# Later start for the streamed modulation-weight pieces in the slot groups of a hybrid gMLP / mLSTM layer

**Trace summary.** One profiled execution on the slowest core, in us unless ns is written; L12 is line 12 of the kernel. 1 busy time (PEld: TensorE's weight loads), 2 busy tenths in 40 slices (PEclk: granted clock), 3 DMA queues, 4 the chain that ended last, 5 costly groups with the idle time before them and its releaser, 6 DMA issues.

```text
span 1182.8 us, 20778 instructions; the slowest of 8 cores (1168.0 to 1182.8 us)
## 1 busy us (share of the span) xinstructions
PE 1025.6 (87%) x6238; PEld 520.9 (44%) x6238; DVE 837.6 (71%) x1938; ACT 592.5 (50%) x1125; POOL 662.2 (56%) x645
## 2 busy tenths in 40 slices
PE   4789779889888999994488876999999999989995
PEld 0244446455444444443345543444444444434442
DVE  0137757768748788788788863888888888348657
ACT  0046545425326676678658887566565656200000
POOL 1466334504303878776746430888999964228554
PEclk9869989989989999995599998999999999999998
DMA  8988878845200101104349855677777773524332
GB/s 211 236 253 233 217 187 204 232 131 169 72 1 10 41 33 41 41 28 134 127 116 211 219 173 187 93 147 167 144 143 135 136 113 37 80 66 149 132 118 90
DMA packets 112495, 155.41 MB, mean 131 GB/s; under 512 B 52864, under 2 KB 61440, under 8 KB 112384
## 3 DMA queue, kind: packets, MB, share of 16 engines
q1 hardware_dynamic: 48368, 109.37, 29.1%
q0 software_dynamic: 51600, 23.06, 16.8%
q10 hardware_dynamic: 12416, 21.64, 6.7%
HBM read 145.63 MB, written 31.47 MB: 150 GB/s over the span
## 4 chain that ended last, share of the span: by engine, by line
PE 59%; DVE 12%; DMA 10%; issue 7%; ACT 7%; POOL 4%; DVEq 1%; ACTq 0%; SPq 0%; POOLq 0%
PE pball L991 25%; PE pball L1032 9%; PE pball L824 7%; DMA s_arena<-w_ada 4%; PE pball L831 4%; DMA s_Sb<-w_ada 4%; PE pball L734 3%; PE pball L720 3%; DMA g_s<-s_mod 2%; ACT s_arena L1280 2%; PE pball L958 2%; ACT s_arena L1239 2%; POOL s_arena L1977 1%; DVE s_arena L1494 1%; DVE s_arena L1492 1%
## 5 line engine op out<-in xcount | busy, mean ns | idle before, releaser
L991 PE MATMUL pball<-s_arena 128*128 128x512 bf16 x1344 | 293.4, 381 | 1.7 <-ACT s_arena L1280 1.7
L991 PEld LDWEIGHTS pball<-s_arena 128*128 128x128 bf16 x1344 | 132.1, 98 | 162.1 <-issue 5.9
L1899 POOL TENSOR_SCALAR s_arena<-s_arena,s_mod 128x512 bf16<-128x512 f32 (+1 forms) x136 | 109.2, 815 | 143.2 <-DMA s_arena<-xoT 83.7
L1032 PE MATMUL pball<-s_arena 128*128 128x512 bf16 x672 | 146.7, 381 | 5.3 <-DVE s_arena L1838 5.3
L1316 ACT ACTIVATE s_xt<-pball,s_fcb,s_fcw 128x512 f32<-128x512 f32 x112 | 86.9, 779 | 73.2 <-PE pball L991 73.1
L824 PE MATMUL pball<-s_arena 128*128 128x512 bf16 x512 | 116.5, 379 | 2.1 <-DVE s_arena L1649 2.1
L720 PE MATMUL pball<-s_arena 128*128 128x512 bf16 (+1 forms) x416 | 108.3, 388 | 6.6 <-DVE s_mod L1555 6.5
L734 PE MATMUL pball<-s_arena 128*128 128x512 bf16 x400 | 113.4, 395 | 0.1
L2020 POOL TENSOR_TENSOR s_arena<-s_xt 128x512 bf16<-128x512 f32 x56 | 71.7, 1280 | 72.7 <-ACT s_xt L1307 72.4
L1812 DVE SCALAR_TENSOR_TENSOR s_xt<-pball,s_fcw,s_xt 128x504 f32<-128x504 f32 x112 | 81.2, 735 | 42.4 <-ACT s_xt L1316 41.9
L1032 PEld LDWEIGHTS pball<-s_arena 128*128 128x128 bf16 x672 | 66.0, 98 | 85.7 <-issue 7.7
(11 more groups left out here) (289 smaller groups left out, 2060.0 us busy)
## 6 DMA issues: line engine op xcount, KB each, us to landing
x1s<-s_arena SPq DMA_DIRECT2D x32, 512.0 KB, 6.3
s_arena<-x1s SPq DMA_DIRECT2D x32, 512.0 KB, 7.3
s_arena<-xoT SPq DMA_DIRECT2D x6, 2048.0 KB, 12.5
s_arena<-xoT ACTq DMA_DIRECT2D x6, 2048.0 KB, 14.8
s_arena<-w_up POOLq DMA_DIRECT2D x42, 256.0 KB, 6.9
s_arena<-w_ada SPq DMA_DIRECT2D x4, 2048.0 KB, 27.5
s_arena<-w_ada SPq DMA_DIRECT2D x32, 256.0 KB, 6.7
s_arena<-xT ACTq DMA_DIRECT2D x4, 2048.0 KB, 14.6
```

The costliest lines, as they stand in the source:

```text
L991: mm = pe.matmul(PB[2 * ((u + 3) % 4) + w], lhsT=w_up[fc % NWU][:, w, k, :], rhs=h2T[:, k, g * 512:(g + 1) * 512], start=(k == 0), stop=(k ...
L1032: mm = pe.matmul(PB[b + hlf], lhsT=gT[fc][:, i * 128:(i + 1) * 128], rhs=w_dn[fc][:, hlf * 512:(hlf + 1) * 512], start=(fc == 0), stop=(fc ...
L1899: ins = pool.tensor_scalar(out=hTs[HB[sl]][:, k, g * W:(g + 1) * W], in0=xin[:, k, :], scalar1=mod[:, 8 + k, vec:vec + 1], scalar2=mod[:, ...
```

**Timings so far.**

| | before |
|---|---|
| median of 3 runs | 1173.98 us (1167.9 to 1181.54) |
| profiled execution | 1184.34 us, span of its slowest core 1182.8 us |
| PE busy | 1025.6 us (87%) |
| DVE busy | 837.6 us (71%) |
| ACT busy | 592.5 us (50%) |
| POOL busy | 662.2 us (56%) |
| granted TensorE clock of the core | 0.944 |
| DMA | 155.41 MB, mean 131 GB/s |

**Reference program.**

```python
mod_x = jnp.einsum('bd,de->be', jax.nn.silu(c), w_ada[l]) + b_ada[l]
sh1, sc1, g1, sh2, sc2, g2 = jnp.split(mod_x[:, None, :], 6, axis=-1)
...
pc_m = jnp.einsum('bld,dn->bln', hc, w_in[l][:, 2 * GMLP_W:])
_, _, ctx_state = mlstm_branch(pc_m, *mparams, zero_state(B))
hx = x * (1 + sc1) + sh1
px = jnp.einsum('bld,dn->bln', hx, w_in[l])
ya = gmlp_mix(px[..., :GMLP_W], px[..., GMLP_W:2 * GMLP_W], gmlp_ln_g[l], gmlp_ws[l], gmlp_bs[l])
hb, o_pre, _ = mlstm_branch(px[..., 2 * GMLP_W:], *mparams, ctx_state)
x = layer_norm(ALPHA * x + g1 * mixer_out(ya, hb, o_pre, mix_norm_g[l], w_out[l]), ln1_g[l], ln1_b[l])
f_x = conv_ffn(x * (1 + sc2) + sh2, w_up[l], ffn_conv_w[l], ffn_conv_b[l], w_down[l], rows)
x = layer_norm(ALPHA * x + g2 * f_x, ln2_g[l], ln2_b[l])
```

**Patch.** Before, groups 2 to 10 add five pieces each and group 11 the last three. After, groups 2 and 3 add none, groups 4, 5 and 6 add seven each, 7 to 10 six each, and 11 three. SyncE issues the first piece only after GpSimd has written the input of group 7 (`s_mdl` at 8), where it issued the first three between the x blocks of groups 4 and 5. The reductions of the finished blocks move accordingly, and the gate work of blocks 4 and 5 no longer waits for a reduction; that of block 6 waits for three instead of four.

```diff
--- before.py
+++ after.py
@@ -51,8 +51,9 @@
 NSLT = GT0[NG]
 NK0 = 4 * NG
 NM3 = 48
-M3 = {n: range(5 * (n - 2), min(5 * (n - 1), NM3)) for n in range(2, 12)}
-M3_MM = {(3, 3): 0, (6, 0): 1, (7, 0): 2, (8, 2): 3, (10, 0): 4, (11, 3): 5}
+M3_N = [7, 7, 7, 6, 6, 6, 6, 3]
+M3 = {4 + j: range(sum(M3_N[:j]), sum(M3_N[:j + 1])) for j in range(8)}
+M3_MM = {(6, 0): 0, (7, 0): 1, (8, 0): 2, (10, 0): 3, (11, 0): 4, (11, 3): 5}
 LOAD_AT = {(2, 2): 7, (3, 1): 8, (4, 0): 9, (4, 2): 10, (5, 2): 11, (6, 1): 12,
            (6, 3): 13, (7, 2): 14, (9, 2): 15, (9, 3): 16}
 HC = [4, 5, 6, 7, 0, 1, 2, 3]
@@ -429,11 +430,10 @@
 
         for n in range(1, 5):
             load_group(n)
-        for m in range(3):
-            mod3_dma(m)
         load_group(5)
         load_group(6)
-        for m in range(3, NM3):
+        sp.wait_ge(s_mdl, 8)
+        for m in range(NM3):
             mod3_dma(m)
 
         def store_ya(i):
@@ -616,8 +616,8 @@
             pe.wait_ge(s_mdl, B_LAST[b] + 1)
             if b:
                 pe.wait_ge(s_gg, b)
-            if b >= 4:
-                pe.wait_ge(s_m3, 1 if b < 6 else 4)
+            if b == 6:
+                pe.wait_ge(s_m3, 3)
 
         def gate_part(b, part, parts):
```

**Estimate beforehand.** In the slot stage TensorE was taken to stay busy only while VectorE gets its taps done in time. With 14 us back and 9 given again, some 5 us net, the forecast was 1168.5 us, range 1157 to 1182.

**Effect.** Run time went up by 0.78%.

The changed kernel takes 1184.13 us (median of 21 runs) against 1174.11 us for the kernel before beside it: the ratio is 1.0078, 95% interval 1.0057 to 1.0099, so it is slower by some 9 us. On another chip the same two kernels gave 1.0033 (0.9995 to 1.0070). Medians are of all executions, but ratios and mean clocks leave out those in which the cores of one die run slower at a lower granted clock, and the one profile that was like this is read on its other die alone (cores 0 to 3). That is less than the 1184.34 us of the profiled execution of before, which lies 10 us above its own median. The totals of the two profiles therefore can't be compared. Their parts can, within the few microseconds by which profiles of one kernel differ.

What follows compares the result with a forecast made beforehand.

Steps and rivals of the forecast that it cites:

- The prediction's rival: 10 us loads stop VectorE, groups 4 to 6 lose 8 us each, about 1184 us; slower by over 1%: 0.12.
- the gain in groups 2 and 3: Groups 2 and 3, without pieces or the first reduction's wait, fall to about 19 us each: 12 to 15 us back.
- TensorE's wait for the reduced block: In groups 2 and 3 TensorE stands 6.0 us for the reduced block; this wait was to go.
- Group 1: Before about 108 us, where the change was taken to start acting; about 19 us long, no change counted.
- The loss in the groups with the pieces: Groups 4 to 6 lose 2 to 3 us each, each group of six half a microsecond: 8 to 10 us.
- The old waits for pieces: VectorE's waits for pieces before the change, about 16 us in all, were to mostly remain.

**Why the prediction was wrong.**

The prediction said 1168.5 us, 5 us faster: 14 us given back by the two emptied groups, 9 us lost in the groups that get the pieces. The change made the kernel about 9 us slower. The prediction's rival had named the very time, 1184 us, but that is luck: it wanted 8 us lost in each of groups 4 to 6, and in the traces they lost 7.7 us together. Lengths below are means of the eight cores in one profile of each kernel.

**The step that failed first: the gain in groups 2 and 3, set at 14 us, was 8.0 us.** The prediction said that these groups take 26 us each and would fall to 19. They took 22.7 and 25.9 us and fell to 20.7 and 19.9. The mechanism was right: TensorE's wait for the reduced block fell from 6.5 to 0.5 us. The size came from one core, the slowest, on which the two groups took 22.3 and 29.3 us, and from ScalarE's gate logarithms taken as group starts: on that core the row at 160.80 us stands for group 4, whose first tap is at 156.99 us, and group 1 takes 20, not 19 us.

**Group 1 was put at nothing and lost 2.7 us.** The prediction let the change act from about 108 us on. But without the first three piece loads between them the x blocks land earlier (the fifth at 96.1 in place of 101.0 us), and group 1, at about 82 to 105 us, went from 20.4 to 23.1 us. It took 21.5 us or more in every kernel with the late start of the loads and 20.0 to 20.6 us in the three without it.

**The loss in the groups with the pieces was sized about right.** It was put at 8 to 10 us: 2 to 3 us in each of groups 4 to 6 and half a microsecond in each group of six. Groups 4, 5 and 6 went from 22.6, 27.2 and 20.4 us to 26.5, 26.5 and 24.9, which is 7.7 us, and groups 7 to 10 took 2.2 us more together. In two more profiles with this placement and three buffers groups 4 to 6 took 80.7 and 79.4 us, where they take 77.9 here and 70.2 before, so 10 us for these three is as likely. The old waits for pieces were 16 us on the slowest core but 8.9 us on the mean core. After the change they are 18.2 us.

These terms give 2.6 us more, with the 2.0 us that groups 11 and 12 gave back. That turns the sign of the forecast, but it is not the 9 us.

**The main cause: seven pieces in a group on a ring of three buffers cost more than the emptied groups give.** The groups with the pieces and group 1 take 12.6 us more, and groups 2 and 3 give 8.0 us. Four adds stand in the last quarter of a group of seven, and the fourth can be asked for only after the first. In group 4 on one core the four adds took from 165.01 to 173.24 us, 5.2 us of that idle, and all taps of the next group stood behind them. With a fourth buffer and nothing else different, on one chip, the changed kernel went from 1.0018 (0.9988 to 1.0049) to 0.9963 (0.9936 to 0.9990) of the kernel before, 6.5 us, and the waits for pieces from 18.6 to 8.9 us.

**How far the buffers explain the slowdown.** A fourth buffer also helps the early placement, so not all of the 6.5 us is part of the slowdown. The kernels side by side, us as the mean of the cores; "gain moved" is the later load of the norm gain, which the fourth buffer needs:

| kernel | ratio to before | groups 1 to 12 | waits for pieces | TensorE idle, groups 1 to 11 |
|---|---|---|---|---|
| early, three buffers (before) | 1 | 263.4 | 8.9 | 28.4 |
| early, four, gain moved | 0.9961 | 256.5 | 0.0 | 26.5 |
| late, three buffers (the change) | 1.0078, 1.0033 | 266.0 | 18.2 | 32.8 |
| late, three, gain moved | 0.9992, 1.0018 | 268.7, 267.4 | 18.4, 18.6 | 32.9, 32.5 |
| late, four, gain moved | 0.9975, 0.9963 | 257.3, 263.4 | 7.8, 8.9 | 26.5, 28.7 |
| late, three, pieces spread | 1.0036 | 264.7 | 5.6 | 29.0 |

With three buffers the late placement costs TensorE 4.1 to 4.5 us more of idle time than the early one, with four buffers 0.0 to 2.2 us. By the ratios, too, late and early are level with four buffers (0.9975 and 0.9963 against 0.9961, whose intervals reach 0.3 to 0.4% either way). The lengths of groups 1 to 12 don't show this: the buffer takes some 7 us from either placement there. So that the ring made the late placement the slower one is borne out by the idle time and the ratios, and not by the lengths.

**Why nothing of the 8.0 us is left even with four buffers.** The 48 adds of 0.75 us have to stand somewhere in VectorE's program between the taps that TensorE waits for. Where they were taken out, groups are 5 us shorter (40.1 against 45.2 us in groups 2 and 3, with four buffers), and where they were put, longer. With the pieces spread over the quarters and three buffers the waits fell to 5.6 us and the ratio only to 1.0036 (1.0008 to 1.0064), since the adds then hold up the taps and the weighting of k in other quarters, and the granted clock was lower (0.9449 against 0.9494 of before on the same chip).

**What was not the cause.** With the loads issued as before and only the adds late, the ratio was 1.0049 (1.0019 to 1.0080). Group 1 was back at 20.6 us, but groups 5 and 12 were longer and groups 1 to 12 took 269.2 us. The late start of the loads is at most a small part.

**What stays open.** The slowdown was 9 us on one chip and 4 us on another, and the traces show 3 to 5 us of it in groups 1 to 12 (266.0 to 268.7 us against 263.4). Where the rest lies is not known. A help of a few microseconds from the later load of the norm gain is not excluded: the kernels with it and three buffers stand at 0.9992 and 1.0018. Nor was it separated how much the granted clock takes.

**What to carry to other kernels.**

Background work that an in-order engine does between its main steps is paid where it stands. Before moving it, count for each step how many buffers later its input is asked for: with a ring of three, the fourth use in one place can come no sooner than a whole landing behind the first (6.5 us in group 4 here). Keep the last piece of a reduction at least a quarter of a group ahead of the reduction: an even split of the same 48 pieces, six in each group, looked milder but put them side by side, and its ratio was 1.0145 where the uneven split had 1.0078 in a measurement of its own. When a buffer is added, give it to the kernel before as well: it gained there too (0.9961). And size a gain from the mean of all cores, not from the slowest core, where the waits were twice the mean.

**What the runs showed of the hardware.**

**A tiny VectorE instruction can stand for the length of a whole GpSimd batch.** In core 5 after the change, near 95 us, VectorE and then GpSimd:

```profile
94.43 0.23 DVE L1398 SCALAR_TENSOR_TENSOR s_ms<-s_ms,s_flags 128x4 f32<-128x4 f32 x1
94.77 6.02 DVE L1400 SCALAR_TENSOR_TENSOR s_ms<-s_ms,s_flags 128x4 f32<-128x4 f32 x1
```

```profile
93.62 0.58 POOL L1883 DMA_DIRECT2D s_arena<-w_in  x1
94.20 0.55 POOL L1884 DMA_DIRECT2D s_arena<-w_in  x1
94.77 6.01 POOL L1899 TENSOR_SCALAR s_arena<-s_arena,s_mod 128x512 bf16<-128x512 f32 x8
```

An instruction on 128 x 4 elements with two inputs in SBUF takes 6.02 us, exactly as long as the eight GpSimd instructions beside it, and TensorE stood 5.8 us behind it. Single instructions of 3.7 to 6.0 us were found in five of the eight cores in each of the two first profiles, at most one per core, at 174 to 187 us before the change and at 95 to 122 us after it. The batch near 100 us starts at 96.8 us after the change and at 101.3 us before, as the mean of the cores; with the loads ordered as before and the adds late it starts at 101.2 us, and the long instructions were at 169 to 170 us. The four of the changed kernel that fall in group 1, 3.7 to 6.0 us each, agree with its 2.7 us more as the mean of eight cores. Other profiles with the late start had some at 94 to 126 us and some at 170 to 184 us, so the place is not fixed, and group 5 took 25.8 to 28.5 us there.

Such a hold is rare. Before the change, the 87 adds (L1526) that began inside a GpSimd batch took 0.94 us in the median, and all but two of them under 1.3 us; the 249 others of the slot stage took 0.75 us, none over 0.76. So most lose less than the length of one GpSimd instruction, and a few lose the whole batch. What singles these out is not shown.

The Trainium skill, page "SBUF — State Buffer", section "SBUF: two separate sides", says that a VectorE instruction with two SBUF inputs and a GpSimd instruction that reads SBUF take a shared port pair as an exclusive lock: whichever starts first has it for the whole instruction. The usual loss of up to 0.53 us on an add agrees with one GpSimd instruction of 0.75 us. The 6.02 us above does not: VectorE was held for all eight instructions of the batch, not one, and there the measurement decides.

**The granted clock differed with the placement on one chip.** There the mean granted clock was 0.9494 for the kernel before, 0.9497 for the change with four buffers, 0.9474 with only the adds late, 0.9449 with the pieces spread and 0.9422 with six in each group. The granted clock has the levels 2.4 and 1.2 GHz, so 0.0072 less is about 2 x 0.0072 x 1175 = 17 us more at the lower level. The profiles (that of before was taken apart from the others) place most of it in the slot stage: from group 1 to the own stage the mean clock was 0.964 before, 0.971 with four buffers, 0.944 with the pieces spread and 0.941 with six in each group, where TensorE had been idle for 28.4, 26.5, 29.0 and 34.9 us. Behind the slot stage it was 0.952 or 0.953 in all four. On the two other chips the kernels lay within 0.0011 of the kernel before. Whether the clock is the cause of a longer stage or follows from its gaps was not separated.
